# Moving gathers, gate weighting and gate layout in a two-stage PEER encoder kernel

**Profiler page.** How to read it: one execution, slowest core, us unless ns; L and a number is a source line. 1 busy time by engine, 2 the same in 40 slices (tenths; PEclk the granted TensorE clock), 3 DMA queues, 4 the chain that set the end, 5 groups by cost and what they waited for, 6 DMA issues and landing times.

```text
span 2053.0 us, 29195 instructions
## 1 busy us (share of the span) xinstructions
PE 1975.1 (96%) x10186; PEld 1680.2 (82%) x10186; DVE 1689.4 (82%) x3324; ACT 981.3 (48%) x2052; POOL 808.5 (39%) x604
## 2 busy tenths in 40 slices
PE   7999998999999999999999997789999999999999
PEld 7977897997788888888888876677888888888887
DVE  2556427998999999999998885877999999999987
ACT  5255324333678778777778772222232222323231
POOL 0544200001222222222227764654565555565653
PEclk9989899999999999999999998889999999999999
DMA  6100212215788887888889999999999999999996
GB/s 256 41 34 1 113 41 103 93 63 187 250 284 269 281 301 266 300 275 285 271 292 373 414 413 413 377 395 391 378 401 401 407 401 401 395 389 403 391 406 249
DMA packets 205381, 585.44 MB, mean 285 GB/s; under 512 B 20160, under 2 KB 57408, under 8 KB 202944
## 3 DMA queue, kind: packets, MB, share of 16 engines
q1 hardware_dynamic: 130992, 313.19, 40.8%
q0 software_dynamic: 73728, 268.47, 35.2%
q10 hardware_dynamic: 528, 2.10, 0.2%
HBM read 507.13 MB, written 76.55 MB: 284 GB/s over the span
## 4 chain that ended last, share of the span: by engine, by line
PE 82%; DMA 8%; DVE 4%; ACT 2%; SPq 2%; issue 1%; POOL 0%; ACTq 0%; DVEq 0%
PE ps L307 25%; PE ps L308 24%; PE ps L309 24%; PE ps L1357 5%; DMA w_raw<-in_uT 3%; DMA arena_a<-in_uT 1%; PE ps L1251 1%; DMA arena_b<-g_dram 1%; PE ps L1321 1%; DMA w_raw<-gel_dram 1%; SPq L381 1%; DMA ring_a<-in_u_rows,expert_ids 1%; PE ps L1192 1%; DVE ring_b L1062 0%; POOL ring_c L777 0%
## 5 line engine op out<-in xcount | busy, mean ns | idle before, releaser
L307 PE MATMUL ps<-v_hi_slots,w_lo 128*128 128x512 f32 x1024 | 401.0, 392 | 20.4 <-DVE w_lo L1096 20.4
L309 PE MATMUL ps<-v_hi_slots,w_lo 128*128 128x512 f32 x1024 | 400.4, 391 | 0.0
L307 PE MATMUL ps<-feat_hi,w_hi 128*128 128x512 f32 (+1 forms) x936 | 362.4, 387 | 16.6 <-DVE w_lo L994 16.6
L308 PE MATMUL ps<-feat_lo,w_hi 128*128 128x512 f32 (+1 forms) x936 | 353.1, 377 | 0.0
L309 PE MATMUL ps<-feat_hi,w_lo 128*128 128x512 f32 (+1 forms) x936 | 352.7, 377 | 0.0
L683 ACT ACTIVATE w_lo<-arena_a 128x512 fp32r<-128x512 f32 x128 | 81.2, 634 | 512.3 <-PE ps L309 407.3
L777 POOL DMA_INDIRECT ring_a<-in_u_rows,expert_ids x86 | 111.6, 1298 | 356.0 <-DVE ring_a L1062 190.6
L307 PEld LDWEIGHTS ps<-v_hi_slots,w_lo 128*128 128x128 f32 x1024 | 193.8, 189 | 62.0 <-issue 12.0
L309 PEld LDWEIGHTS ps<-v_hi_slots,w_lo 128*128 128x128 f32 x1024 | 193.7, 189 | 40.4
L307 PEld LDWEIGHTS ps<-feat_hi,w_hi 128*128 128x128 f32 x936 | 177.9, 190 | 46.9 <-DVE w_lo L994 18.1
L309 PEld LDWEIGHTS ps<-feat_hi,w_lo 128*128 128x128 f32 x936 | 177.3, 189 | 32.3
(11 more groups left out here) (182 smaller groups left out, 4571.4 us busy)
## 6 DMA issues: line engine op xcount, KB each, us to landing
arena_a<-in_v SPq DMA_DIRECT2D x128, 512.0 KB
w_raw<-in_uT SPq DMA_DIRECT2D x85, 512.0 KB
gel_dram<-arena_b SPq DMA_DIRECT2D x128, 256.0 KB
g_dram<-arena_a SPq DMA_DIRECT2D x64, 512.0 KB
w_raw<-gel_dram SPq DMA_DIRECT2D x128, 256.0 KB
arena_a<-in_uT SPq DMA_DIRECT2D x43, 512.0 KB
w_raw<-in_w_all SPq DMA_DIRECT2D x17, 1024.0 KB, 5.7
arena_b<-g_dram SPq DMA_DIRECT2D x32, 512.0 KB
```

Of the source, the lines that this page charges most:

```text
L307: nc.tensor.matmul(out, lh, rh, start=first, stop=False)
L308: nc.tensor.matmul(out, lh, rl, start=False, stop=False)
L309: return nc.tensor.matmul(out, ll, rh, start=False, stop=last)
```

**Timings so far.**

| | before |
|---|---|
| median of 3 runs | 2054.91 us (2053.99 to 2057.58) |
| profiled execution | 2054.91 us, span 2053.0 us |
| TensorE busy | 1975.1 us, 96% |
| VectorE busy | 1689.4 us, 82% |
| ScalarE busy | 981.3 us, 48% |
| GpSimd busy | 808.5 us, 39% |
| moved by DMA | 585.44 MB, mean 285 GB/s |

**Computes.**

```python
def chunk_fn(xc):                      # 128 tokens
    q = (xc @ wq).astype(jnp.float32).reshape(PEER_CHUNK, PEER_HEADS, 2, PEER_HALF)
    s = jnp.einsum('chpe,hpke->chpk', q, sk)
    sv, si = lax.top_k(s, PEER_TOPK)   # 8 heads, 2 halves, 128 keys, top 16
    comb = (sv[:, :, 0, :, None] + sv[:, :, 1, None, :]).reshape(PEER_CHUNK, PEER_HEADS, 256)
    cv, ci = lax.top_k(comb, PEER_TOPK)
    i1 = jnp.take_along_axis(si[:, :, 0], ci // PEER_TOPK, axis=-1)
    i2 = jnp.take_along_axis(si[:, :, 1], ci % PEER_TOPK, axis=-1)
    e = i1 * PEER_NKEYS + i2           # one of 16384 experts
    g = jax.nn.softmax(cv, axis=-1)
    hid = jnp.einsum('cd,chkd->chk', xc, u[e])
    a = jax.nn.gelu(hid, approximate=False) * g
    return jnp.einsum('chk,chkd->cd', a, v[e])
```

**Patch.** Four things change together. The gate table in DRAM is laid out by block of tokens first, so a store has 4 KB in one piece for each partition where it had 1 KB; a load still has 1 KB pieces. The multiply of GELU values by gates (`weigh`) moves from VectorE to GpSimd, in line with the gathers, and the split of its first result on ScalarE and VectorE moves behind the whole first stage. The items are paced differently: one a slab in the first 90 slabs of the first stage (it was four in three) and three a slab after that (it was 13 in four), 204 in the first stage in place of 243, and the rest over 125 slabs of the second stage in place of 126. The groups of the gate table are spread over 116 slabs from slab 5 on, where it was 108 from slab 7 on; v's first loads and the first loads of GELU values and gates are counted from there, five slabs later.

```diff
--- before.py
+++ after.py
@@ -50,7 +50,7 @@
 
 def group_slab(g):
 
-    return 7 + g * 108 // NG_DEN
+    return 5 + g * 116 // NG_DEN
 
 
 def topk_slab(q):
@@ -60,12 +60,12 @@
 
 def dots_by(e):
 
-    return 4 * min(e + 1, 90) // 3 + 13 * max(e - 89, 0) // 4
+    return min(e + 1, 90) + 3 * max(e - 89, 0)
 
 
 def items_by(e):
 
-    return min(ITEMS, dots_by(NK - 1) + (ITEMS - dots_by(NK - 1)) * (e + 1) // 126)
+    return min(ITEMS, dots_by(NK - 1) + (ITEMS - dots_by(NK - 1)) * (e + 1) // 125)
 
 
 GELU_LATE = min(e for e in range(NK) if items_by(e) >= DOTS) + 2
@@ -279,7 +279,7 @@
         softmax_tiles = (0, 4, 1, 2, 3, 5)
         softmax_step = {t: topk_slab(32 * i + 31) + 1 for i, t in enumerate(topk_tiles)}
         softmax_step[0] = softmax_step[4] = -1
-        flip_slab = {t: softmax_step[t] + 3 if t else 4 for t in range(DT)}
+        flip_slab = {t: softmax_step[t] + 3 for t in range(DT)}
 
         def groups_in(e):
             return [g for g in range(NG_DEN) if group_slab(g) == e]
@@ -377,10 +377,8 @@
                 load_u(e + 3)
 
             def store_g(b, piece):
-                c0 = 4 * piece
-                sp.dma_start(g_dram[c0:c0 + 4, :, b, :].rearrange("c p x -> p c x"),
-                             Gst[:, b % 2, CH * c0:CH * (c0 + 4), :].rearrange("p (c e) t -> p c (e t)", c=4)
-                             ).then_inc(g_out[b % 2], 16)
+                sp.dma_start(g_dram[b, :, 32 * piece:32 * piece + 32, :],
+                             Gst[:, b % 2, 32 * piece:32 * piece + 32, :]).then_inc(g_out[b % 2], 16)
 
             def load_v(e):
                 sp.dma_start(vr[:, e % 4, :], io["v"][e]).then_inc(v_in[e % 4], 16)
@@ -391,7 +389,7 @@
             def load_gates(c, piece):
                 b0 = 4 * piece
                 sp.dma_start(G2[c % 2][:, b0:b0 + 4, :, :],
-                             g_dram[c, :, b0:b0 + 4, :].rearrange("p b (e t) -> p b e t", e=CH)
+                             g_dram[b0:b0 + 4, :, CH * c:CH * c + CH, :].rearrange("b p e t -> p b e t")
                              ).then_inc(G_in[c % 2], 16)
 
             v_first = group_slab(8 * NBLK - 9) + 6
@@ -700,8 +698,7 @@
                     if e == 124:
                         act.wait_ge(g_out[1], 64 * (NBLK // 2))
                     v_split_hi(e - 124)
-                if e == 126:
-                    a_split_hi(0)
+            a_split_hi(0)
 
             def gelu_hid(chunk):
                 act.wait_ge(item_ok, DOTS if chunk else 192)
@@ -778,12 +775,29 @@
                     out=ring[n % RING], out_offset=None, in_=io["u_rows"] if n < DOTS else v_rows,
                     in_offset=bass.IndirectOffsetOnAxis(ap=eidx[:, s, j:j + 1], axis=0)).then_inc(row_in[n % RING], 16)
 
+            def weigh(e):
+                pool.wait_ge(gel_in[e % 4], 16 * (e // 4 + 1))
+                if e % CH == 0:
+                    pool.wait_ge(G_in[e // CH % 2], 64 * (e // CH // 2 + 1))
+                if e >= 2:
+                    pool.wait_ge(a_lo, e - 1)
+                else:
+                    pool.wait_ge(u_lo, NK)
+                nc.gpsimd.tensor_tensor(
+                    Aw[:, e % 2, :].rearrange("p (b t) -> p b t", t=BLK),
+                    gel2[:, e % 4, :].rearrange("p (b t) -> p b t", t=BLK),
+                    G2[e // CH % 2][:, :, e % CH, :], ALU.mult).then_inc(a_mul, 1)
+
             pool.wait_ge(qp_mm, 4 * HEADS)
             before_v = dots_by(NK - 1)
             for n in range(before_v + 2):
                 gather(n)
+            weigh(0)
+            weigh(1)
             sent = before_v + 2
             for e in range(NK):
+                if e + 2 < NK:
+                    weigh(e + 2)
                 while sent < min(ITEMS, items_by(e) + 3):
                     gather(sent)
                     sent += 1
@@ -1080,16 +1094,6 @@
             def v_split_lo(e):
                 dve.wait_ge(v_hi, e + 1)
                 tt(vl[e % 4], vr[:, e % 4, :], vh[:, e % 4, :].bitcast(F32), ALU.subtract).then_inc(v_lo, 1)
-
-            def weigh(e):
-                dve.wait_ge(gel_in[e % 4], 16 * (e // 4 + 1))
-                if e >= 2:
-                    dve.wait_ge(a_lo, e - 1)
-                if e % CH == 0:
-                    dve.wait_ge(G_in[e // CH % 2], 64 * (e // CH // 2 + 1))
-                tt(Aw[:, e % 2, :].rearrange("p (b t) -> p b t", t=BLK),
-                   gel2[:, e % 4, :].rearrange("p (b t) -> p b t", t=BLK), G2[e // CH % 2][:, :, e % CH, :],
-                   ALU.mult).then_inc(a_mul, 1)
 
             def a_split_lo(e):
                 dve.wait_ge(a_hi, e + 1)
@@ -1119,16 +1123,12 @@
                         dot(n)
                         n += 1
                 while n < dots_by(e):
-                    if n == dots_by(NK - 3):
-                        weigh(0)
-                        weigh(1)
-                    if n == dots_by(NK - 1) - 3:
-                        a_split_lo(0)
                     dot(n)
                     n += 1
                 for t in softmax_tiles:
                     if max(softmax_step[t], 0) == e:
                         softmax_rest(t)
+            a_split_lo(0)
             for e in range(NK):
                 if e + 1 < NK:
                     a_split_lo(e + 1)
@@ -1143,8 +1143,6 @@
                         weighted_add(k)
                     if k == n and e + 3 < NK:
                         v_split_lo(e + 3)
-                    if k == n and e + 2 < NK:
-                        weigh(e + 2)
                 n = items_by(e)
             dve.wait_ge(y_in, 16 * DT)
             for i in range(2 * DT):
@@ -1456,7 +1454,7 @@
     nc = bacc.Bacc("TRN2", target_bir_lowering=False, num_devices=1)
     f32 = mybir.dt.float32
     io = {k: nc.dram_tensor("in_" + k, v.shape, f32, kind="ExternalInput").ap() for k, v in data.items()}
-    scratch = dict(s_dram=(HEADS, P, 4, 256), g_dram=(NK // CH, P, NBLK, CH * BLK), gel_dram=(NK, P, NDEN), y_dram=(DT, P, D))
+    scratch = dict(s_dram=(HEADS, P, 4, 256), g_dram=(NBLK, P, NK, BLK), gel_dram=(NK, P, NDEN), y_dram=(DT, P, D))
     io.update({k: nc.dram_tensor(k, s, f32, kind="Internal").ap() for k, s in scratch.items()})
     outs = dict(y_prompt=(1, 512, D), y_sample=(1, 256, D))
     io.update({k: nc.dram_tensor(k, s, f32, kind="ExternalOutput").ap() for k, s in outs.items()})
```

**Predicted.** It took TensorE to pace the second stage, with DMA, at best 413 GB/s, becoming the limit there as in the late first stage; 27 - 12 - 3 + 2 = 14 us slower gave 2069 us, range 2032 to 2095.

**After the run.** Change in run time: +4.1%.

The changed kernel took 2139.87 us (median of 4 runs, 2128.8 to 2142.01) beside 2054.45 us for the kernel before in the same measurement: 1.041 times the time before, with a 95% interval of 1.037 to 1.045, so 85 us slower. The profiled executions have spans of 2053.0 us before and 2143.3 us after.

What follows compares the result with a forecast made beforehand.

Steps and rivals of the forecast that it cites:

- terms for the layout and for the multiply: Layout: larger gate-store packets save perhaps 3 us of saturated time; multiply: fits in a second-stage slab on GpSimd, no cost.
- term for the pacing: Gathers move to the second stage: 27 us slower there, 12 us faster in the late first stage.
- larger packets of the gate stores: Late first stage: larger packets save a little of the DMA-saturated time, perhaps 3 us.
- priced the move at nothing: Second stage: GpSimd's 0.9 us multiply fits beside 2.46 gather issues of about 1.5 us; VectorE, freed, is not the limit.
- 12 us won in the late first stage: Last 38 slabs of the first stage, DMA-bound: 5 MB less to move, 12 us faster at 403 GB/s.
- 27 us lost in the second: Second stage: with DMA capped at 413 GB/s, slabs about 4% longer, 125 x 5.5 x 0.04 = 27 us slower.
- 430 GB/s: Second stage: DMA rate needed for 2.34 MB a slab instead of 2.17, where it was 398 before.
- TensorE's wait there as unchanged: Seam between the stages: the 11.6 us wait on the operand split counted as unchanged, despite a later gate store.
- 2 us for the later split: Seam: the split now comes after the last GELU, adding 2 us.

**Why the prediction had the direction and missed the size.**

The prediction was 2069 us, 14 us slower, with a range of 2032 to 2095; measured were 2139.87 us beside 2054.45, 85 us slower. It placed the loss in the second dense stage, the 128 slabs of v with 24 matmuls each, and there it lies (803.1 us in place of 710.9), but its terms for the layout and for the multiply were wrong, and its term for the pacing was too small.

**The main cause is the gate layout, and the prediction had its sign wrong.** The prediction counted "larger packets of the gate stores" as 3 us won. With the layout alone changed, the kernel took 2092.91 us, 1.022 times (1.017 to 1.027) the kernel before, about 45 us slower; with the layout alone undone, the changed kernel came down from 1.041 to 1.022, by 39 us. So about half of the 85 us are the layout's, whether it is put in alone or taken out last. The failed step is one of reading: the old table lies so that four blocks of a group of eight slabs are 4 KB in one run for each partition, and the change cuts the loads into 1 KB pieces while it joins the stores. The small pieces went from the first stage, where DMA moved 283 GB/s over 600 to 1000 us and had room, to the second, where the kernel before already kept the DMA engines at a share of 1.02 and moved 398 GB/s. It is the size of the pieces that counts and not where they lie: with the stores in 1 KB pieces as before and 1 KB loads from pieces that lie one behind another in DRAM the kernel was as slow (1.021, 1.016 to 1.025).

The layout's cost in the second stage has two sides. One is throughput: with the layout alone changed, a 1 KB packet took 48 ns of a DMA engine and a 4 KB packet 168 ns, so the same bytes in 1 KB pieces take about 15% longer. At the same DMA share of 1.03, with TensorE busy throughout, 390 GB/s were moved behind a load of gates and 406 in a window without one. The other is lateness: the last of four loads is issued in the fourth slab of eight and is wanted for the multiply of the next group, and VectorE waited 57.6 us for gates in 600 us of the second stage in place of 13.4. With all four issued at the group's first slab these waits were gone and the time fell from 1.022 to 1.012 times the time before, while ScalarE's wait for v went from 3.9 us before to 76.2. One earlier order of the loads thus won half back; other orders were not tried.

The Trainium skill, "DMA: Bandwidth & Descriptors", section "Specifications", puts the smallest transfer at line rate at 512 bytes. By that rule pieces of 1 KB would be free; here they were not, beside other traffic on full DMA engines (48 ns for 1 KB where 4 KB took 168), and the measurement decides.

**The multiply on GpSimd was mis-sized, and it does not free VectorE.** The prediction took 0.9 us for it, from another operation of 128x512, added 2.46 issues of gathers of about 1.5 us, concluded that this fits in a slab of 5.5 us and priced the move at nothing. The multiply took 1.46 us at the median (1.26 at the least; 0.69 us on VectorE before), and there are gaps of 0.3 us between gathers, which the prediction left out. In the changed kernel GpSimd was busy for 487.62 us of 94.8 slabs, with 49.7 us of such gaps: 5.7 us a slab, above TensorE's 5.5. It waited 0.9 us for VectorE in these 600 us, where it had waited 241.8 before, so its stream is one that now sets the pace, and a late load of gates (26.7 us of waits) holds up the gathers behind it too. With the multiply on GpSimd but the old pacing and layout it was busy for 4.8 us a slab, 5.2 with the gaps, and TensorE kept the pace.

The multiply also lengthens what runs beside it. In the changed kernel, VectorE first and GpSimd second, around 1705 us (start, duration, engine, instruction):

```profile
1704.07 1.32 DVE L1084 SCALAR_TENSOR_TENSOR sparse<-ring_c,sparse 128x1024 f32<-128x1024 f32 x1
1705.48 2.14 DVE L1084 SCALAR_TENSOR_TENSOR sparse<-ring_a,sparse 128x1024 f32<-128x1024 f32 x1
```

```profile
1705.09 1.45 POOL L786 TENSOR_TENSOR arena_a<-w_raw,gates_b 128x512 f32<-128x512 f32 x1
```

The item that began 0.39 us after the multiply ends at 1707.62 us, 1.08 us after the multiply's end; one that meets no multiply takes 1.28. It did nearly all of its work after the multiply, as if it had stood still until then. Over the whole trace, the 135 weighted adds of v rows that overlap no multiply took 1.28 us on average and 1.32 at most; the 121 that overlap one took 1.86 on average and 3.03 at most. This is what the Trainium skill says in "SBUF — State Buffer", section "Who interferes with whom": a VectorE instruction with two inputs in SBUF contends with a GpSimd instruction that reads SBUF, for a shared read interface. Both conditions hold here, and the trace agrees with that rule. With the multiply moved and the first split late, the rest as before, the mean item took 1.63 to 1.71 us, VectorE was busy for 571.65 us of 600 in place of 539.53, GpSimd for 514.93 in place of 342.85, and the kernel took 1.013 times (1.009 to 1.017) the time before. Little of that was lost in the second stage, where TensorE kept the pace: it took 716.0 us in the profiled execution in place of 710.9, but began 8.6 us later. With the multiply alone moved back, the changed kernel fell from 1.041 to 1.032, and its second stage from 803.1 to 792.5 us. How much of that is GpSimd's longer stream and how much the longer items on VectorE, no run separates.

**The pacing had the right mechanism and too small a size.** The prediction had 12 us won in the late first stage and 27 us lost in the second, because DMA would be asked for 430 GB/s and had shown 413 at best. With the pacing alone changed, the first stage became 12 us shorter (the second began at 1325.6 in place of 1337.5 us) and the second 39 us longer (749.9 in place of 710.9), and the kernel took 1.011 times (1.006 to 1.016) the time before. DMA did not reach 413 there: it moved 404 GB/s over 600 us, at which the 430 asked for would stretch a slab from 5.5 to about 5.9 us (an estimate), and a slab took 5.8. VectorE's multiply was what the operand's split waited for, but VectorE was busy for 5.3 us a slab, under TensorE's 5.5, and waited 47.6 us of the 600 for DMA.

**TensorE's clock is a part of the loss that the prediction had no term for.** In the second stage of the changed kernel TensorE waited more often, and behind such waits its granted clock was at 0.50 (1.2 GHz): for 46.2 us of the stage where it was 15.3 before. A matmul took 0.43 us at that level and 0.22 at the full one, so an estimate from these numbers is that half of the 31 us more, about 15 of the 92 us by which the stage grew, went to the lower clock. TensorE's waits thus cost more than their own length.

**The parts about add up.** The new layout, the multiply with the late split, and the pacing by themselves gave 1.022 x 1.013 x 1.011 = 1.047, beside the 1.041 (1.037 to 1.045) of the whole. They hid little in one another's slack, which fits the kernel before: in its second stage TensorE and VectorE were busy for 594.72 and 539.53 us of 600, at a DMA share of 1.02.

**The seam hides a loss of the layout's.** The seam is the passage from the first dense stage to the second. The prediction took TensorE's wait there as unchanged and allowed 2 us for the later split. The wait grew from 11.6 to 29.4 us, but the stalls ahead of it shrank by about as much, so the second stage began at 1335.6 in place of 1337.5 us. With the layout alone undone in the changed kernel, the wait was 14.2 us and the second stage began at 1315.8 us: there the layout costs about 20 us ahead of the second stage, which hid what the rest of the change won there. With the layout alone changed it is 3 us, so this cost comes only together with the other parts. What fits is a queue held up: the first four loads of gates held SyncE's queue for 18.5 us in the changed kernel, with the GELU stores behind them, and for 1.8 us with the layout undone. But with the layout alone changed they held it for 22.8 us, at little cost, so the way from the queue to the wait stays open. These are single profiled executions.

**What to carry to other kernels.**

When a table goes through DRAM, write down the contiguous run of both the store and the load, before and after; a layout that joins one cuts the other, and the small pieces belong in the stage whose DMA has room. Before work is moved to an idle engine, look at what will run beside it: a GpSimd multiply of 1.46 us that reads SBUF made VectorE's weighted add take 1.86 us on average where they met, in place of 1.28. Add up the new engine's whole stream as well, gaps included: it was 5.7 us a slab against TensorE's 5.5. And where three resources are each at about 90% or more, a stage has little slack to hide a change in: each of the three parts cost 1 to 2% by itself.

**What the runs showed of the hardware.**

- On full DMA engines a packet of 1 KB took 48 ns and one of 4 KB 168 ns. Behind loads of gates in 1 KB pieces 390 GB/s were moved at a share of 1.03, beside 406 in a window without them and 413 at 1.04 with 4 KB pieces. The step between the pieces in DRAM, 16 KB or 1 KB, made no difference (1.022 and 1.021).
- VectorE's multiply-add of 128x1024 with two inputs in SBUF took 1.28 us alone and, where it overlapped a GpSimd multiply of 128x512 (1.46 us), 1.86 us on average and 3.03 at most.
- GpSimd left 0.3 us between the issues of two gathers.
- Behind a 4.3 us wait of TensorE the granted clock was at 0.50 for 6.8 us, and a matmul took 0.43 us in place of 0.22.
- DMA moved 416 GB/s, at a share of 1.03, over 1150 to 1300 us of the changed kernel, in the late first stage; in the second stage no kernel came above 404 over 600 us.
